# Probabilities turned ahead of each step's chunk in the attentions, and the last third of u multiplied in pieces at the end of the first memory attention

**Trace summary.** One profiled execution on the slowest core, in us unless ns is written; L12 is line 12 of the kernel. 1 busy time (PEld: TensorE's weight loads), 2 busy tenths in 40 slices (PEclk: granted clock), 3 DMA queues, 4 the chain that ended last, 5 costly groups with the idle time before them and its releaser, 6 DMA issues.

```text
span 1718.9 us, 20309 instructions
## 1 busy us (share of the span) xinstructions
PE 1347.9 (78%) x8918; PEld 918.9 (53%) x8918; DVE 617.8 (36%) x821; ACT 418.8 (24%) x570; POOL 9.9 (1%) x64
## 2 busy tenths in 40 slices
PE   8999978676656755566666557589999999999998
PEld 7999724142212212221222122168988889898886
DVE  5666501001100110010011001057866676686665
ACT  5754400000000000000000000054544335443441
POOL 2000000000000000000000000000000000000000
PEclk9999989898777888777888878899999999999999
DMA  9545799999999999999999999994555655345660
GB/s 302 174 144 218 320 414 427 428 427 427 428 427 427 428 429 427 427 428 427 427 427 427 428 429 427 419 314 153 172 193 181 214 172 187 109 144 175 196 210 35
DMA packets 132233, 540.07 MB, mean 314 GB/s; under 512 B 8528, under 2 KB 90800, under 8 KB 108080
## 3 DMA queue, kind: packets, MB, share of 16 engines
q1 hardware_dynamic: 132128, 538.76, 79.2%
q10 hardware_dynamic: 16, 0.00, 0.0%
HBM read 537.69 MB, written 1.05 MB: 313 GB/s over the span
## 4 chain that ended last, share of the span: by engine, by line
PE 53%; DMA 36%; DVE 4%; SPq 3%; ACT 2%; issue 2%; DVEq 0%
DMA big<-in_w_dram 35%; PE bank L1758 8%; PE bank L2074 8%; PE bank L104 7%; PE bank L106 7%; PE bank L105 7%; PE bank L1787 4%; PE bank L2075 4%; SPq L95 3%; PE bank L592 1%; PE bank L1108 1%; PE bank L555 1%; PE bank L1720 1%; PE bank L1713 1%; DVE lo_b L335 1%
## 5 line engine op out<-in xcount | busy, mean ns | idle before, releaser
L1758 PE MATMUL bank<-big,xe 128*32 128x512 f32 x1984 | 283.9, 736 | 253.7 <-DMA big<-in_w_dram 253.7
L1758 PEld LDWEIGHTS bank<-big,xe 128*32 128x32 f32 x1984 | 77.9, 132 | 457.8 <-issue 457.8
L335 DVE TENSOR_TENSOR lo_b<-raw_b,hi_b 128x2048 fp32r<-128x2048 f32 x90 | 205.6, 2290 | 108.9 <-ACT hi_b L321 108.9
L1850 DVE TENSOR_TENSOR x<-bank,x 128x512 f32<-128x512 f32 x60 | 41.5, 691 | 526.1 <-PE bank L1702 526.1
L2074 PE MATMUL bank<-xT,hi_b 128*128 128x512 f32 x576 | 204.3, 398 | 0.0
L321 ACT CAST hi_b<-raw_b 128x2048 fp32r<-128x2048 f32 x91 | 172.9, 1904 | 20.5 <-PE bank L106 20.4
L1787 PE MATMUL bank<-big,gT 128*32 128x512 f32 x936 | 131.7, 713 | 52.8 <-DMA big<-in_w_dram 52.8
L2075 PE MATMUL bank<-xT,lo_b 128*128 128x256 f32 x576 | 161.7, 281 | 0.0
L2074 PEld LDWEIGHTS bank<-xT,hi_b 128*128 128x128 f32 x576 | 108.2, 188 | 26.4
L2075 PEld LDWEIGHTS bank<-xT,lo_b 128*128 128x128 f32 x576 | 108.8, 189 | 0.6
L1787 PEld LDWEIGHTS bank<-big,gT 128*32 128x32 f32 x936 | 36.8, 128 | 133.2 <-issue 133.2
(11 more groups left out here) (337 smaller groups left out, 2178.0 us busy)
## 6 DMA issues: line engine op xcount, KB each, us to landing
big<-in_w_dram SPq DMA_DIRECT2D x190, 2048.0 KB, 20.7
raw_b<-in_w_ffn_in_dram SPq DMA_DIRECT2D x44, 1024.0 KB, 5.1
raw_b<-in_w_ffn_out_dram SPq DMA_DIRECT2D x22, 1024.0 KB, 5.1
raw<-in_w_in_dram SPq DMA_DIRECT2D x15, 1024.0 KB, 9.3
raw_b<-in_b_w_in_dram SPq DMA_DIRECT2D x10, 1024.0 KB, 5.2
raw_b<-in_w_mix_out_dram SPq DMA_DIRECT2D x8, 1024.0 KB, 5.0
raw_b<-in_a_w_in_dram SPq DMA_DIRECT2D x7, 1024.0 KB, 12.5
raw<-in_w_out_dram SPq DMA_DIRECT2D x4, 1024.0 KB, 5.5
```

What stands on the lines that cost most here:

```text
L335: dve.tensor_tensor(self.lo[i % NRAW], self.raw[i % NRAW], self.hi[i % NH].bitcast(F32), ALU.subtract).then_inc(*self.s_lo.up(i))
L1758: last = pe.matmul(hb.t[32 * e:32 * e + 32, :], xe[:, k, 32 * e:32 * e + 32], each[e][k // 4][:, k % 4 * 512:(k % 4 + 1) * 512], start=(k ...
```

**Timings so far.**

| what | us |
|---|---|
| time, median of 3 runs | 1720.98 (1720.72 to 1723.72) |
| the profiled execution's own time | 1720.13 |
| span of that execution in the trace | 1718.9 |
| TensorE matmuls busy | 1347.9 (78%) |
| VectorE busy | 617.8 (36%) |
| ScalarE busy | 418.8 (24%) |
| chain that ended last | TensorE 53%, DMA 36%, VectorE 4%, SyncE's queue 3%, ScalarE 2%, issue 2% |

**Computes.**

```python
def gmlp_mixer(u, v, ln_g, ln_b, w_s, b_s):
    u = jax.nn.gelu(u)
    v = layer_norm(jax.nn.gelu(v), ln_g, ln_b)
    ...
    sv = jnp.einsum('gts,bcsgd->bctgd', w, vc) + b_s.T[None, None, :, :, None]
    return u * sv.reshape(B, S, W_MIX)

def memory_cross_attention(q_mem, mem, w_kv):
    ...
    s = jnp.einsum('bshd,bmhd->bhsm', q, k).astype(jnp.float32) * HEAD_DIM ** -0.5
    p = jax.nn.softmax(s, axis=-1).astype(v.dtype)
    return jnp.einsum('bhsm,bmhd->bshd', p, v).reshape(B, S, W_MEM)

def second_block(...):
    for i in range(DEPTH_2):
        if i % N_MIXERS == 0:
            h = x @ a_w_in[li]
            u, v, q_mem = jnp.split(h, [W_MIX, 2 * W_MIX], axis=-1)
            mix = gmlp_mixer(u, v, ...)
        else:
            ...
            mix = moba_attention(q, k, v)
        mem_out = memory_cross_attention(q_mem, mem, w_mem_kv[i])
        sub = jnp.concatenate([mix, mem_out], axis=-1) @ w_mix_out[i]
        x = layer_norm(ALPHA * x + sub, ln_mix_g[i], ln_mix_b[i])
        x = layer_norm(ALPHA * x + swiglu(x, w_ffn_in[i], w_ffn_out[i]), ln_ffn_g[i], ln_ffn_b[i])
```

**Modification.** In `pe_attend` the fill of a step moves behind the turn of the probabilities, and in `dve_attend` behind the copy of the turned ones; this holds for all three attentions. In `mem0` the last third of u is no longer one product at step 2: a quarter of it (the upper half of the contraction for the first 128 columns) comes at step 5, a quarter at step 7, and the other half (the second 128 columns) behind the attention. Its GELU is taken by ScalarE straight from the bank after the attention, instead of a copy followed by a GELU in SBUF. The weight split that stood ahead of that copy stays at step 2.

```diff
--- before.py
+++ after.py
@@ -555,8 +555,6 @@
                         last = pe.matmul(b.t[:, i * w:(i + 1) * w], part[k][0], part[k][1],
                                          start=(k == 0), stop=(k == len(part) - 1))
             last.then_inc(*a.s_score.up(a.base + step))
-        for go in fill.get(step, ()):
-            go()
         if 0 <= step - 2 < len(a.units):
             u = step - 2
             job, hs = a.units[u]
@@ -567,6 +565,8 @@
             for i in range(0, n, P):
                 last = pe.transpose(b.t[:, i:i + P], a.p[u % 4][:, i:i + P], ident[:, :])
             last.then_inc(*a.s_p_turned.up(a.base + u))
+        for go in fill.get(step, ()):
+            go()
         for job, k in a.ripe(step):
             h0, nh = job.groups[k]
             n = a.out_at[job.name, k]
@@ -2059,6 +2059,23 @@
                     last = pe.mm3(b.t[:, at], wh[:, c, k], wl[:, c, k], xh[:, c, :], xl[:, c, :], c + j == 0, c + j == KT)
             last.then_inc(*s["used_b"].up(i, name))
 
+        def across_parts(name, evicted, n):
+
+            got = []
+
+            def one(j, blocks):
+                if not got:
+                    got.extend([*w.get(pe), ps.take(name, evicted, name, hold=True)])
+                    pe.wait_ge(*got[3].was)
+                wh, wl, i, b = got
+                k, at = slice(j * P, (j + 1) * P), slice(j * S, (j + 1) * S)
+                for c in blocks:
+                    last = pe.mm3(b.t[:, at], wh[:, c, k], wl[:, c, k], xh[:, c, :], xl[:, c, :], c + j == 0, c + j == KT)
+                if j == 1:
+                    last.then_inc(*s["used_b"].up(i, name))
+                    ps.let(name)
+            return [lambda: one(0, range(KT // 2)), lambda: one(0, range(KT // 2, KT)), lambda: one(1, range(KT))]
+
         x_both = m.xT_both.rearrange("p (c n) -> p c n", c=KT)
 
         def across_wide(name, part, n):
@@ -2189,8 +2206,10 @@
                                              m.wsT[:, h * P:(h + 1) * P], start=True, stop=True)
                 last.then_inc(*s["spatial"].up(i))
 
-        fill = {0: [lambda: across(("uT", 1), ev, 0)], 2: [lambda: across(("uT", 2), ev, 0)], 3: [spatial]}
+        last_u = across_parts(("uT", 2), s["gelu"], 0)
+        fill = {0: [lambda: across(("uT", 1), ev, 0)], 3: [spatial], 5: [last_u[0]], 7: [last_u[1]]}
         pe_attend(pe, ps, self.mem0, m.ident, fill)
+        last_u[2]()
         for i in range(0, 12, 4):
             ps.let(("sp", i))
         banks, cat = {}, pair(m.catT)
@@ -2328,13 +2347,15 @@
             evict(("uT", i), m.uT[:, 2 * i * S:(2 * i + 2) * S])
 
         def gelu_u():
-            for i in range(3):
+            for i in range(2):
                 at_ = slice(2 * i * S, (2 * i + 2) * S)
                 act.wait_ge(*s["evicted_b"].of(("uT", i)))
                 act.activation(m.uT[:, at_], m.uT[:, at_], ACT.Gelu_apprx_tanh).then_inc(*s["gelu"].up(("uT", i)))
 
         u_part(0)
-        act_attend(act, ps, self.mem0, {0: [lambda: u_part(1)], 2: [lambda: u_part(2)], 3: [gelu_u]})
+        act_attend(act, ps, self.mem0, {0: [lambda: u_part(1)], 2: [split], 3: [gelu_u]})
+        act.wait_ge(*s["used_b"].of(("uT", 2)))
+        act.activation(m.uT[:, 4 * S:6 * S], ps.of(("uT", 2))[:, :], ACT.Gelu_apprx_tanh).then_inc(*s["gelu"].up(("uT", 2)))
         for i in range(0, 12, 4):
             at_ = slice((i // 2) * S, (i // 2 + 2) * S)
             act.wait_ge(*s["mixed"].of(("product", i)))
```

**Effect.** Change in run time: -0.30%.

| | before | changed |
|---|---|---|
| time, median of 8 runs each, us | 1722.63 (1720.28 to 1723.86) | 1716.71 (1714.31 to 1719.22) |
| ratio to before, 95% interval | | 0.9970 (0.9961 to 0.9979) |
| span of the profiled execution, us | 1718.9 | 1713.7 |

The account below looks back on a forecast made before the run. TensorE was taken to bound the kernel around the change, weight transfers the routed experts. Gains of 3.1, about 2.5 and 0.6 us sum to 6.2, less 0.4 for new waits: 1715.2 us, range 1711.8 to 1718.4.

Parts of the forecast that it names:

- End of the first memory attention: End of `mem0`: u's pieces cover most of 2.6 us of TensorE waits and keep the clock up; 3.1 us gain together.
- 1.4 us of waits: End of the first memory attention: gain from covering TensorE's 2.6 us of waits, with some 1.2 us of waiting left.
- 1.7 us of clock: Behind the first memory attention: nine matmuls took 3.64 us at clock 0.59, would take 1.96 at 0.98; 1.7 us back.
- The last attention: `moba`: a projection hides the copy of the probabilities; about 2.5 of 3.4 us of waits go.
- the steps from 12 on have nothing to move: Last attention: steps from 12 on have no projection and keep their waits; no separate size given.
- The first attention: `mix`: most of 2.1 us of waits go, but experts' weight transfers may absorb part; 0.6 us counted.
- the absorption: Experts after the first attention: their weight transfers may absorb part of its gain, so 0.6 us of 2.1 was counted.
- The strongest way to the other side: Turns wait for ScalarE's exponentials, late weight chunks delay the feed-forward; ten units waiting 0.9 us each would end at 1724 us.

**Why the forecast of about 6 us faster came out right, and which of its terms did not.**

**The main cause.** The kernel went from 1722.63 to 1716.71 us (ratio 0.9970, interval 0.9961 to 0.9979) because TensorE, which sets the pace outside the experts, waited less for VectorE's copies of the probabilities in the three attentions (in the first from 2.1 to 0.4 us, in the last from 3.4 to 0.6 us) and ran at its higher clock behind the first memory attention, where it had idled. In the profiled executions, which differ by 5.2 us, the new order took 2.2 us off the first attention and 1.4 us net off the last; the u in pieces together with the order took 1.8 us of waits and 1.6 us of half-clock matmuls off the end of the first memory attention, of which 1.0 us came back. With the new order in the first and last attention alone the ratio was 0.9975 (0.9966 to 0.9985), so by the medians the larger part of the gain is the order's; with the pieces of u alone and the old order it was 0.9991 (0.9982 to 1.0000), and with the new order everywhere and u whole 0.9984 (0.9974 to 0.9994). The gain in time, 5.9 us, is the 5.8 us that was forecast; the forecast time was 1.5 us too low since it counted from 1720.98 us, the median of three runs, where that of eight was 1722.63.

**End of the first memory attention, forecast at 3.1 us: 2.4 us.** The forecast was 1.4 us of waits, with 1.2 us left, and 1.7 us of clock. Measured were 1.8 us (25.77 to 23.97 us from the first scores to the first matmul on the output weights) and 1.6 us (3.64 to 2.06 us for nine matmuls, the granted clock at 1.00 and no more at 0.59). That is 3.4 us. The step that was missing is the chain behind it: ScalarE's list has the GELU of u's last piece ahead of the first cast of the spatial product, so it stood 2.50 us waiting for TensorE while the cast was ready, and the norm, whose first instruction came right behind VectorE's and ScalarE's work without a wait for TensorE, started 1.0 us later behind the tenth output-weight matmul than before (12.17 against 11.16 us). With the GELU moved behind the cast, the stretch from the tenth output-weight matmul to the norm was 11.04 us and no more 12.17; the time of that kernel (1716.81 us) doesn't resolve it. The Trainium skill, PSUM — Partial Sum Buffer, section Engine vs sequencer instructions, states that ScalarE's and VectorE's queues are strictly first in, first out; this trace agrees for ScalarE, since the ready cast began 1.15 us after its product (1193.84 against 1192.69), behind the GELU that had waited.

**The last attention, forecast at 2.5 us: 3.8 us gained, 2.4 us lost again.** The forecast had 2.5 of 3.4 us of waits for copied probabilities going, and 2.8 us went (waits of 0.85, 0.97 and 0.96 us; one of 0.61 stayed). Up to the scores of step 14 the gain was 3.8 us, as shorter gaps than the listed waits went too: the pair of steps from 1470.38 to 1479.53 us had no such wait before and took 9.15 us, and then 8.88. What the forecast had wrong is that the steps from 12 on have nothing to move: steps 13, 16 and 19 have products with the output weights, and the order moved them too, one of them away from a wait that it had covered. At step 16 the turn of the probabilities waits for a bank that VectorE is still reading (for the low part of the heads' output), and 12 matmuls had stood ahead of it. Without them TensorE waits 0.85 us there and its clock falls to 0.53. With this product alone put ahead again, the wait and the fall were gone and the attention took 74.53 us, against 76.98 in the changed kernel and 78.34 before; the whole kernel took 1712.53 us. Put right together with the GELU, it took 1711.91 us, ratio 0.9943 (0.9929 to 0.9956).

**The first attention, forecast at 0.6 us of 2.1: 2.2 us.** The forecast held that the weight transfers of the experts would absorb most of it, as they bound that stage. Most of the waits for copied probabilities went, as forecast (2.1 to 0.4 us), though a wait for VectorE ahead of the output product grew from 0.65 to 1.10 us; the absorption is not what the runs point to. The windows over the whole attention, before and then changed:

```profile
56.03:158.36 102.33, 99.46 (x850) 96.21 (x851) 68.30 (x96) 54.84 (x108) 0.00 (x0) 1.00 0.44 146
56.65:156.77 100.12, 98.58 (x851) 95.80 (x852) 68.06 (x96) 55.19 (x108) 0.00 (x0) 1.00 0.44 149
```

TensorE's idle time fell from 2.87 to 1.54 us and the busy time that the profile gives it by 0.88 us, both at a clock of 1.00; what the 0.88 us are is not shown. The attention took 100.1 us in all six kernels with the new order, against 102.33 before, and from its end to the next attention the profiled executions took 1012.24 us before and 1012.41 us changed, so there the lead passed through. But that stretch varied from 1011.2 to 1014.4 us between kernels that don't differ in it, more than the 2.2 us, so one pair of executions can't show it. The six kernels with the new order took 1012.5 us there on average and the two with the old one 1012.9; with the whole lead absorbed they would have taken 2.2 us more and not 0.4 less. And with the new order in the first and last attention alone the kernel was 4.3 us faster (2.6 to 5.9), where the last attention gave 1.2 us in its trace. Both speak against the absorption, and neither settles how much of it there is.

**The strongest way to the other side**, turns that wait for the exponentials and late weight chunks, did not come: no turn waits for an exponential in the changed kernel's list of waits around the first and last attention, and from the norm to the last attention's first scores, with the feed-forward in between, it took 223.02 us against 223.05. The sum of 6.2 us less 0.4 us was near the 5.2 us of the profiles because the missed gains (0.3 us of waits and clock in the first memory attention, 1.3 us in the last attention, 1.6 us in the first) and the missed losses (1.0 and 2.4 us) nearly cancel; the changed execution also began its first attention 0.6 us later. The forecast time of 1715.2 us with its range of 1711.8 to 1718.4 holds the median of 1716.71; the direction was argued rightly, and that the total fitted so well was partly luck.

**What stays open.** Putting the product at step 16 of the last attention back lowered the median by 4.2 us and the ratio by 0.0033, more than the 2.45 us of its stretch. And with the new order everywhere and u whole, the first memory attention was 1.8 us longer than before in the one profiled execution; 0.3 to 0.55 us of it are longer waits, and how much of the rest is chance in the clock was not settled.

**What to carry to other kernels.**

When filler work is moved in an engine's list, look not only at the wait that it shall now cover but at each one that it covered until now: a list of steps with one rule for all steps can have one, as here, where the old order was the better one, and it is found by the wait that is new in the profile, with its line and releaser. When a piece of work moves to the end on one engine, follow its consumer too: an engine that waits in its list for the late piece holds up ready work behind it. And measure such changes by stretches between the same instruction in two timelines; here stretches repeated to 0.1 us at an equal clock, while whole spans varied by several us. A trace is one execution, though: in the kernel with the pieces alone, the first and the last attention, whose instructions were unchanged, were 1.5 and 1.7 us longer than in the kernel before, by the clock.

**What the runs showed of the hardware.**

The granted clock of TensorE had two levels in these traces, full and half of it (2.4 and 1.2 GHz); the Trainium skill, TensorE: Matmul & The Clock Gate, section What's actually happening, names the same two levels and says that recent activity decides between them, and these traces agree: windows lie at 1.00 or at 0.50, or between the two where the clock changed within them, and each fall described here came behind waits. What I had not expected is that short waits were enough, and that the same waits did not always bring it. At the end of the first memory attention the clock fell in all three kernels that had a row of three waits there (1.0, 0.6 and 1.0 us in two of them; 1.4, 0.6 and 1.0 us in the third, where it fell behind the first), and in none of the five that had not, one of which had waits of 0.51 and 0.98 us there. Behind the wait of 0.85 us near the end of the last attention it fell in three profiled executions of four (76.98, 77.10 and 77.16 us against 75.57 without the fall: 1.4 to 1.6 us more, beside a wait of 0.85). And behind waits of 1.5 us in the first and 1.0 us in the last attention it fell in the kernel with the pieces alone and not in the kernel before, whose instructions there are the same. So a wait of 0.85 us on TensorE cost up to 2.45 us here. The same instructions ran with and without the fall; that this is what makes whole times spread is likely and not shown, as only one execution of each kernel was traced.
